# The sample tile as tile 16 of 33 instead of tile 32, with the five engines' orders written as tables

## The diff under test

The sample tile becomes tile 16, and prompt tiles 16 to 31 become tiles 17 to 32. The planner and its due times go, and five literal lists take its place. A prompt tile behind the sample tile finds its keys and values by its ordinal, which leaves the sample tile out; the sample tile's own keys and values take a ring slot all the same. The prompt mask in the score banks is written again after tile 16 (`um`), the convolution history is carried past tile 16, the cache loads are spread over GpSimd's list, and two waits are added (square_f on rf, rf on fin). The host puts the input rows and takes the output rows in the new order. All matmuls keep their shapes and number.

```diff
@@ head of the file
-SAMPLE = 32
+SAMPLE = 16
...
+KEPT = [SAMPLE, NT - 4, NT - 3, NT - 2, NT - 1]
+
+
+def ordinal(n):
+
+    return n - 1 if n > SAMPLE else n
...
 def keeps(n):
-    return n >= NT - 5
+    return n in KEPT
...
+def earlier_reader(n):
+
+    if n == SAMPLE + 1:
+        return SAMPLE
+    if ordinal(n) < RING:
+        return None
+    return n - 3 if n == SAMPLE + 2 else n - 2
...
-ORDERS, START, END, TURNS, EV_USES = make_plan()
-PE_ORDER, ACT_ORDER, DVE_ORDER, POOL_ORDER, SP_ORDER = (ORDERS[e] for e in ("PE", "ACT", "DVE", "POOL", "SP"))
+PE_ORDER = order("""
...
+    g_14.1 p_14 V_16 p_14.1 Pb_17 Pa_17 Pq_17 S_16.2 wo_15 wo_15.1 st_16 S_16.3 Pk_17 Pk_18 Ph_18 Pc_18 V_16.1 S_17 Pq_18 g_15 p_15 g_15.1 p_15.1 Pb_18 S_17.1 Ph_19 Pc_19 V_16.2 Pv_17 S_17.2
+    V_16.3 Pz_17 Pa_18 S_17.3 V_17 Pq_19 Pk_19 V_17.1 Pb_19 V_17.2 S_18 wo_16 wo_16.1 st_17 V_17.3 Pv_18 S_18.1 Pa_19 Pv_19 Pz_18 S_18.2 V_18 g_16 g_16.1 p_16 S_18.3 p_16.1 wo_17 wo_17.1 S_19
+    Pq_20 st_18 V_18.1 Pk_20 Ph_20 S_19.1 V_18.2 V_18.3 Pz_19 Pa_20 Pc_20 S_19.2 g_17 p_17 g_17.1 Pv_20 V_19 p_17.1 S_19.3 V_19.1 wo_18 Pb_20 V_19.2 S_20 wo_18.1 Pz_20 S_20.1 Pk_21 Pq_21 V_19.3
+    Ph_21 st_19 Pa_21 g_18 Pc_21 st_20 S_20.2 p_18 V_20 g_18.1 p_18.1 Pb_21 S_20.3 wo_19 V_20.1 Pv_21 S_21 wo_19.1 Pq_22 V_20.2 Pz_21 S_21.1 V_20.3 Pv_22 Ph_22 Pc_22 S_21.2 Pk_22 g_19 Pa_22 V_21
+    st_21 S_21.3 Pb_22 g_19.1 p_19 V_21.1 p_19.1 S_22 V_21.2 wo_20 Pq_23 wo_20.1 Pz_22 S_22.1 Pk_23 Ph_23 V_21.3 S_22.2 Pc_23 Pa_23 Pv_23 S_22.3 V_22 V_22.1 g_20 p_20 Pb_23 S_23 g_20.1 wo_21
+    V_22.2 V_22.3 p_20.1 S_23.1 st_22 wo_21.1 Pz_23 Ph_24 Pc_24 S_23.2 V_23 Pk_24 Pa_24 Pq_24 Pb_24 S_23.3 g_21 V_23.1 g_21.1 p_21 p_21.1 S_24 wo_22 V_23.2 Pv_24 st_23 wo_22.1 S_24.1 V_23.3 Ph_25
...
+    V_29.2 S_30 Pz_29 Pa_30 V_29.3 Pc_30 S_30.1 g_27 g_27.1 p_27 S_30.2 p_27.1 Pk_31 wo_28 st_29 wo_28.1 V_30 S_30.3 V_30.1 Pq_31 Pb_30 V_30.2 S_31 Pz_30 Pv_31 Ph_31 Pc_31 V_30.3 S_31.1 wo_29
+    Pa_31 Pb_31 wo_29.1 S_31.2 st_30 Pq_32 Pk_32 S_31.3 V_31 V_31.1 g_28 p_28 Ph_32 S_32 V_31.2 Pc_32 Pv_32 V_31.3 S_32.1 Pz_31 g_28.1 S_32.2 V_32 wo_30 p_28.1 wo_30.1 V_32.1 st_31 S_32.3 g_29
+    Pa_32 Pb_32 Pz_32 V_32.2 V_32.3 g_29.1 p_29 wo_31 st_32 wo_31.1 p_29.1 g_30 wo_32 wo_32.1 p_30 g_30.1 p_30.1 g_31 p_31 g_31.1 p_31.1 g_32 p_32 g_32.1 p_32.1
+""")
+DVE_ORDER = order("""
...
+    m_15.1 sz_15 y_14 m_15.2 m_15.3 u_16 m_15.4 ys_14 m_15.5 gm_13 m_15.6 gm_13.1 m_15.7 rd_15 taps_16 sa_16 sm_0 m1_14 fin_13 m1_14.1 v_16 m_16 b_16 y_15 m_16.1 sz_16 u_17 taps_17 gm_14 m_16.2
+    m_16.3 gm_14.1 ys_15 sa_17 b_17 m_16.4 m_16.5 fin_14 m1_15 m1_15.1 m_16.6 rd_16 m_16.7 um_0 m_17 u_18 m_17.1 gm_15 gm_15.1 taps_18 m_17.2 b_18 m_17.3 fin_15 u_19 m_17.4 v_17 m_17.5 y_16 sz_17
...
+POOL_ORDER = order("""
+    rx_0 rx_1 rx_2 rx_3 hist_0 hist_1 rx_4 hist_2 rr_0 hist_3 rr_1 rm_0 rr_2 pT_0 pT_1 rm_1 gf_0 gx_0 gx_0.1 hist_4 rf_0 rm_2 gx_1 gx_1.1 rx_5 pT_2 cv_0.1 rf_1 rr_3 gx_2 gx_2.1 rx_6 rf_2 pT_3 rm_3
+    hist_5 rr_4 pT_4 rx_7 ck_3 gx_3 hist_6 gx_3.1 rf_3 pT_5 rm_4 ck_1 rr_5 rx_8 ck_0.1 gx_4 hist_7 gx_4.1 rf_4 rm_5 rx_9 gx_5 pT_7 gx_5.1 rr_6 rf_5 pT_6 hist_8 rm_6 rx_10 hist_9 rr_7 cv_2.1 gx_6
+    ck_2 rm_7 gx_6.1 rf_6 pT_8 rr_8 gx_7 gx_7.1 pT_9 rf_7 hist_10 rx_11 cv_0 rm_8 hist_11 rr_9 ck_2.1 gx_8 rx_12 gx_8.1 ck_0 rf_8 rm_9 rr_10 gx_9 rx_13 gx_9.1 hist_12 cv_3 pT_10 rf_9 rm_10 rr_11
+    hist_13 gx_10 rx_14 rm_11 gx_10.1 rf_10 pT_12 pT_11 ck_1.1 hist_14 rr_12 gx_11 gx_11.1 rx_15 rf_11 rm_12 hist_15 pT_13 cv_1 rr_13 gx_12 rx_16 gx_12.1 rf_12 cv_3.1 rm_13 rr_14 gx_13 gx_13.1
+    cv_2 pT_14 cv_1.1 rx_17 ck_3.1 rf_13 rm_14 hist_16 ck_0.2 ck_3.3 hist_17 ck_1.2 ck_0.3 ck_3.2 rx_18 rr_15 cv_2.2 ck_2.2 ck_1.3 ck_2.3 gx_14 gx_14.1 pT_16 rf_14 pT_15 rm_15 cv_1.2 cv_1.3 cv_3.2
+    rx_19 gx_15 cv_0.2 hist_18 cv_0.3 cv_2.3 cv_3.3 gx_15.1 rf_15 rr_16 rm_16 rr_17 rx_20 gx_16 hist_19 pT_17 gx_16.1 rf_16 rm_17 rr_18 gx_17 pT_18 hist_20 rx_21 gx_17.1 pT_19 rm_18 rf_17 rr_19
+    rx_22 gx_18 gx_18.1 rf_18 rm_19 hist_21 rr_20 rx_23 gx_19 gx_19.1 hist_22 rf_19 pT_20 rm_20 pT_21 rr_21 hist_23 rx_24 gx_20 gx_20.1 rf_20 pT_22 rr_22 rm_21 rx_25 gx_21 gx_21.1 rf_21 rr_23
...
-    return 128 * max(0, 4 - n)
+    return 0 if n == SAMPLE else 128 * max(0, 4 - ordinal(n))
...
-                if n in (0, SAMPLE):
-                    PE.wait_ge(s_mask, 2 if n else 1)
+                if n in (0, SAMPLE, SAMPLE + 1):
+                    PE.wait_ge(s_mask, {0: 1, SAMPLE: 2, SAMPLE + 1: 3}[n])
...
-                if n >= RING:
-
-                    ACT.wait_ge(s_S, 4 * (n - 1))
+                if earlier_reader(n) is not None:
+                    ACT.wait_ge(s_S, 4 * earlier_reader(n) + 4)
                 bank = bank_of(("P", n, "k"))
-                c = 128 * (n % RING)
+                c = 128 * (ordinal(n) % RING)
                 S_.copy(out=KT[:, :, c:c + 128], in_=bank[:].rearrange("p (j t) -> p j t", t=128)).then_inc(s_k, 1)
...
+                ACT.wait_ge(s_rf, n - 1)
...
             def mask():
-
-                DVE.wait_ge(s_xTd, GROUP)
                 V_.memset(scores_ps[64:128, :, 0:64], MASK)
                 V_.memset(scores_ps[0:64, :, 576:640], MASK).then_inc(s_mask, 1)
+
+            def mask_prompt():
+
+                DVE.wait_ge(s_xTd, GROUP)
+                mask()
+
+            def mask_prompt_again():
+
+                DVE.wait_ge(s_exp, 8 * SAMPLE + 8)
+                mask()
 
...
             def history(n):
 
-                if n == SAMPLE:
-                    POOL.wait_ge(s_u, n + 1)
-                    G_.tensor_copy(out=cso[:, 8:40].rearrange("p (j s t) -> p j s t", s=4, t=2), in_=u[:, n % 2].rearrange("p j (s t) -> p j s t", t=34)[:, :, :, 32:34]).then_inc(s_cso, 1)
+                POOL.wait_ge(s_u, n + 1)
+                if n == NT - 1:
+                    G_.tensor_copy(out=cso[:, 0:8].rearrange("p (j t) -> p j t", t=2), in_=u[:, n % 2, :, 128:130]).then_inc(s_cso, 1)
                     return
                 POOL.wait_ge(s_taps, n)
-                POOL.wait_ge(s_u, n + 1)
-                if n < SAMPLE - 1:
-                    G_.tensor_copy(out=u[:, (n + 1) % 2, :, 0:2], in_=u[:, n % 2, :, 128:130]).then_inc(s_hist, 1)
-                else:
-                    G_.tensor_copy(out=cso[:, 0:8].rearrange("p (j t) -> p j t", t=2), in_=u[:, n % 2, :, 128:130]).then_inc(s_cso, 1)
+                if n == SAMPLE - 1:
                     POOL.wait_ge(s_small, 16)
-                    streams = u[:, (n + 1) % 2].rearrange("p j (s t) -> p j s t", t=34)
+                    streams = u[:, SAMPLE % 2].rearrange("p j (s t) -> p j s t", t=34)
                     G_.tensor_copy(out=streams[:, :, :, 0], in_=scu[:, :, :, 0])
                     G_.tensor_copy(out=streams[:, :, :, 1], in_=scu[:, :, :, 1]).then_inc(s_hist, 1)
+                elif n == SAMPLE:
+                    prompt = u[:, (SAMPLE + 1) % 2]
+                    G_.tensor_copy(out=prompt[:, :, 0:2], in_=prompt[:, :, 128:130]).then_inc(s_hist, 1)
+                    streams = u[:, SAMPLE % 2].rearrange("p j (s t) -> p j s t", t=34)
+                    G_.tensor_copy(out=cso[:, 8:40].rearrange("p (j s t) -> p j s t", s=4, t=2), in_=streams[:, :, :, 32:34]).then_inc(s_cso, 1)
+                else:
...
+                    POOL.wait_ge(s_fin, n - 1)
...
-        m["xa"] = np.concatenate([x_prompt[c], x_sample[own].reshape(128, 1024)], axis=0)
-        p = np.concatenate([p_prompt[0, c], p_sample[0, own].reshape(128, 256)], axis=0)
+        first = 128 * SAMPLE
+        m["xa"] = np.concatenate([x_prompt[c, :first], x_sample[own].reshape(128, 1024), x_prompt[c, first:]], axis=0)
+        p = np.concatenate([p_prompt[0, c, :first], p_sample[0, own].reshape(128, 256), p_prompt[0, c, first:]], axis=0)
```

More of the change, by code:

```diff
@@ L77 @@
-WARM = 16
-LOADER = "SP"
-TAKES = {"X": 0.45, "P": 1.79, "S": 0.56, "V": 0.29, "st": 0.16, "wo": 1.73, "g": 1.73, "p": 0.43,
[4 rows of a table removed]
[L86 to L92, removed]
-BEFORE = {"Tx": 0.95, "TQ": 0.95, "Ty": 0.95, "Tm": 0.95}
@@ L94 @@
-AFTER = {"x": 2.0, "L": 3.6, "Tx": 0.87, "TQ": 0.85, "Ty": 0.87, "Tm": 1.3, "ystore": 1.1, "pT": 3.0}
-LATER = 1.2
-ENGINE = {}
[L97 to L100, removed]
-READ_BY = {"q": "q", "k": "k", "v": "v", "a": "sa", "h": "h", "c": "u", "b": "b", "z": "sz", "st": "rd", "wo": "m1", "g": "t", "p": "gm"}
+LOADER = "SP"
@@ L105, in keeps @@
+WARM = 16
+KEPT = [SAMPLE, NT - 4, NT - 3, NT - 2, NT - 1]
+def ordinal(n):
+    return n - 1 if n > SAMPLE else n
 def keeps(n):
-    return n >= NT - 5
+    return n in KEPT
 def kv_index(n):
-    return n - (NT - 5)
+    return KEPT.index(n)
+def earlier_reader(n):
[4 more added lines that the diff above has]
+    return n - 3 if n == SAMPLE + 2 else n - 2
 def tenant(c):
     return max((b for b in range(c) if PLACE[b] == PLACE[c]), default=None)
-def takes(u):
-    what, n, j = u
-    t = TAKES.get(what, 0.5)
-    if what == "W":
-        return {"DVE": 0.39, "ACT": 0.61}[CAST_BY[n]] if n < 64 else {"DVE": 0.66, "ACT": 1.04}[CAST_BY[n]]
```

(193 more changed lines are left out.)

168 lines of the change are left out of this document (66 added, 102 removed), and 17 rows, old and new, of tables (EDGE, TAKES).

## The computation

```python
def prompt_layer(x, p, ...):
    xn = rmsnorm(x, norm_in)
    h, bg, cg, zc, q, k, v, za = project_in(xn, w_in)          # 1024 -> 8 x 512
    u = cg * h
    u_ext = jnp.pad(u, ((0, 0), (CONV_W - 1, 0), (0, 0)))
    yc = bg * short_conv(u_ext, conv_w, S) * jax.nn.silu(zc)   # 3 taps, causal
    ...                                                        # keys: own chunk of 64 and 8 before
    ya = band_attention(qc, k_band, v_band, rel, valid, rel_bias).reshape(B, S, D_ATT)
    ya = ya * jax.nn.silu(za)
    x = x + merge_out(yc, ya, norm_conv, norm_att, w_out)
    x = per_layer_embed(x, p, ple_norm, w_ple_gate, w_ple_proj)
    return x, k_state, v_state, conv_state                     # k, v of the last 512 frames

def sample_layer(x, p, cache_k, cache_v, conv_buf, ...):
    ...                                                        # the same projections
    u_ext = jnp.concatenate([conv_buf.astype(u.dtype), u], axis=1)
    ...
    k_all = jnp.concatenate([cache_k.astype(kh.dtype), kh], axis=1)   # 512 cached + 32 own
    v_all = jnp.concatenate([cache_v.astype(vh.dtype), vh], axis=1)
    ya = band_attention(qh, k_all, v_all, rel, None, rel_bias).reshape(B, S, D_ATT)
    ...                                                        # merge and embedding as above
```

## The kernel as it stood

| | |
|---|---|
| time, median of 3 | 953.75 us (953.27 to 955.64) |
| span of the profiled execution, slowest core (the profile gives no other time of it) | 947.2 us |
| spans of the 8 cores | 937.2 to 947.2 us |
| mean granted TensorE clock, by core | 0.968 to 0.977 |
| TensorE matmul busy | 876.2 us (92%) |
| VectorE busy | 647.8 us (68%) |
| ScalarE busy | 588.5 us (62%) |
| GpSimd busy | 243.5 us (26%) |

### Profiler output for the unedited kernel

One profiled execution on the slowest core, in us unless ns is written; L12 is line 12 of the kernel. 1 busy time (PEld: TensorE's weight loads), 2 busy tenths in 40 slices (PEclk: granted clock), 3 DMA queues, 4 the chain that ended last, 5 costly groups with the idle time before them and its releaser, 6 DMA issues.

```text
span 947.2 us, 33893 instructions; the slowest of 8 cores (937.2 to 947.2 us)
## 1 busy us (share of the span) xinstructions
PE 876.2 (92%) x12992; PEld 622.0 (66%) x12992; DVE 647.8 (68%) x1263; ACT 588.5 (62%) x1175; POOL 243.5 (26%) x435
## 2 busy tenths in 40 slices
PE   2878999999999999999999999999999999998974
PEld 1766756676676677777776677777777766675631
DVE  3477677667677677777777767777777767677732
ACT  3665667566676666666666676666666666665532
POOL 2100123222332322222223332222222222221523
...
GB/s 271 308 325 263 185 106 128 121 119 127 105 139 105 139 121 130 122 127 119 132 133 133 126 149 106 124 128 115 118 133 127 120 158 131 144 77 145 134 96 78
DMA packets 271151, 134.22 MB, mean 142 GB/s; under 512 B 249360, under 2 KB 257808, under 8 KB 267792
## 3 DMA queue, kind: packets, MB, share of 16 engines
...
...
## 4 chain that ended last, share of the span: by engine, by line
PE 72%; DMA 13%; DVE 5%; issue 3%; ACT 3%; POOL 1%; SPq 1%; DVEq 0%; ACTq 0%; POOLq 0%
PE bk L597 28%; PE bk L693 10%; PE bk L592 10%; DMA PT<-Pe 6%; PE bk L680 6%; PE bk L683 6%; PE scores L632 4%; PE pv L660 3%; PE bk L703 2%; DMA late<-late 2%; PE scores L640 2%; DMA VC<-wa 2%; DMA xr<-xa 1%; ACT Pe L818 1%; DVE nm L990 1%
## 5 line engine op out<-in xcount | busy, mean ns | idle before, releaser
L597 PE MATMUL bk<-xsT,Win 128*128 128x128 bf16 x6336 | 382.7, 220 | 8.9 <-DVE Win L894 5.5
L597 PEld LDWEIGHTS bk<-xsT,Win 128*128 128x128 bf16 x6336 | 361.7, 98 | 20.3 <-issue 10.5
L818 ACT ACTIVATE Pe<-scores,nm 128x640 bf16<-128x640 f32 (+4 forms) x264 | 199.0, 757 | 126.8 <-DVE nm L990 116.7
L990 DVE TENSOR_REDUCE nm<-scores 128x1 f32<-128x640 f32 (+4 forms) x264 | 196.5, 775 | 37.1 <-PE scores L640 35.6
L693 PE MATMUL bk<-Wg,late 128*128 128x512 bf16 x528 | 127.2, 384 | 6.5 <-DMA late<-late 5.9
L592 PE MATMUL bk<-Win,xsT 128*128 128x512 bf16 x528 | 125.3, 383 | 0.4 <-DVE u L947 0.2
L1133 POOL TENSOR_TENSOR xr<-xr,gt 128x512 f32<-128x512 f32 x66 | 83.8, 1270 | 82.1 <-DVE gt L1034 80.7
L1099 POOL TENSOR_TENSOR st<-st,cst 128x1 f32<-128x1 f32 x99 | 21.2, 214 | 270.9 <-ACT late L824 125.5
L1034 DVE SCALAR_TENSOR_TENSOR gt<-gt,bk 128x512 f32<-128x512 f32 x66 | 44.9, 682 | 65.2 <-ACT gt L835 63.4
L693 PEld LDWEIGHTS bk<-Wg,late 128*128 128x128 bf16 x528 | 49.6, 99 | 60.6 <-issue 11.9
L1022 DVE SCALAR_TENSOR_TENSOR xr<-bk,st,xr 128x512 f32<-128x512 f32 x66 | 49.4, 748 | 52.2 <-PE bk L683 52.2
...
## 6 DMA issues: line engine op xcount, KB each, us to landing
...
Wg<-wa SPq DMA_DIRECT2D x8, 1024.0 KB, 17.4
Wout<-wa SPq DMA_DIRECT2D x6, 1024.0 KB, 15.4
...
VC<-wa SPq DMA_DIRECT2D x5, 1024.0 KB, 14.3
...
PT<-Pe SPq DMA_TRANSPOSE x132, 3.8
```

Source lines behind the costliest of these rows:

```text
L597: i = T_.matmul(bank[:, 128 * j:128 * j + 128], lhsT=Win[:, d, f:f + 128], rhs=X[:, d, :], start=(d == 0), stop=(d == 7), skip_group_check ...
L818: S_.activation(out=Pe[:, j % 2, lo // 128:5, e, :], in_=scores_ps[:, e, lo:640].rearrange("p (b k) -> p b k", k=128), func=AF.Exp, bias=n ...
L990: V_.tensor_reduce(out=nm[:, n % 2, h:h + 1], in_=scores_ps[:, e, keys_from(n):640], axis=mybir.AxisListType.X, op=ALU.max, negate=True).t ...
```

## A guess before measuring

The prediction took TensorE to bound the steady part, but not the end, and summed waits: 953.75 us less 8.4 us at the end plus 1.5 us in the middle, about 947 us, 8 times in 10 between 939 and 954.

## Measured

Faster: a run takes 0.65% less time than it did.

The changed kernel took 947.24 us (median of 20) against 953.19 us (median of 20 on the same chip): ratio 0.9935, 95% interval 0.9916 to 0.9955, so about 6 us faster.

The account below looks back on a forecast made before the run.

Parts of the forecast that it names:

- The term of the end: End of the kernel: with a prompt tile last, shorter waits for probability transposes and keys take off 8.4 us.
- 5.7 us: End: final transpose of the probabilities lands after 3.8 us instead of 9.5 us, away from cached-value loads.
- 2.7 us at the keys: End: the sample tile's scores waited 2.7 us for its keys; most of that goes.
- The term of the middle: Middle, around the moved sample tile: loads, second mask and narrow instructions leave 1.5 us of new waits.
- the ground given for the 1.5 us: Middle: TensorE can fill with projections of tiles 17 to 19, and the DMA engines have 0.29 free.
- The rival to a slower time: Middle: attention falls behind, TensorE stands for two 7.2 us load landings, about 960 us; slower given 0.13.

## Review

### Why the time fell by 6 us: the predicted total was met by luck

**The main cause of the gain is the start, which the prediction left out.** The prediction spoke of the end and the middle only. With the new order of the first 148 us alone, and the sample tile still last, the kernel took 936.04 us against 949.31 us, ratio 0.9858. With everything new but the start it was 1.4% slower than before. The gain of 6 us is a gain of 13 us in the start less some 7 us lost behind it (0.9935 against 0.9858, each against the kernel before on its own chip). With the new start TensorE's idle time, as the mean of eight cores, fell by 12.2 us, 9.3 of them in the first 100 us.

**How the start gains.** The weights, 25 chunks of 1 MB, arrive and are cast over the first 100 us or so at a DMA share of 0.91 to 1.02, and TensorE can only use what has been cast. The old lists first load a bias table and x of tiles 2, 1 and 3, then x of tile 0: the first square of x starts at 14.7 us, against 6.8 us with tile 0's x first. That is worth nothing by itself. With only the first DMA issues changed the ratio was 0.9994, because TensorE then waited 9.1 us for the last casts of q's weights. With the whole head new, casts of q's weights ahead of the bias table, and the load of the norm's gain behind the weights, 7 us were gained. The rest is the order behind it, worth about as much again. The old one goes on to v, h and c of single tiles as soon as q and k have been used for some. With the new head in front of it, it ran into weights not yet cast: TensorE waited 8.0 us in one piece between 25 and 50 us. The new one does q, k and v of all of tiles 0 to 3 first, so each piece of weight that arrives feeds four tiles' projections; this reading comes from the lists and the waits, and no run takes it apart from the rest of the order. By 50 us TensorE has done 461 matmuls in place of 285, and with fewer pauses its granted clock from 25 to 50 us is 1.00 (2.4 GHz) in place of 0.81. The Trainium skill, "Perfetto Trace Analysis", section "Matmul Optimizations", says that the engine scales its power with utilization and wants matmuls back to back; these two stretches agree. With the new head and the old order behind it the clock was 0.87 at only 14.69 us of busy time, so busy time alone doesn't order the three.

**The term of the end had the right direction, and its larger part was priced too high.** The prediction took 8.4 us off the end: 5.7 us because the last transposes of the probabilities would no longer share the DMA engines with cached loads, and 2.7 us at the keys. The idle time in the last 100 us fell by 6.4 us, from 23.1 to 16.7 us, and it fell alike in every kernel with the sample tile in the middle and the new end (16.1 to 16.9 us), so the direction was right. The sharing named for the 5.7 us was a smaller part of it. The kernel before without any cached load was 3.3 us faster (1.6 to 5.0), and its last 100 us lost only 1.9 us of idle time, though TensorE's wait for those transposes had fallen from 6.5 to 0.8 us; waits of 3.5 us for another transpose and of 3.3 us for the keys stood there. The wait for the keys did go with a prompt tile last, so it hangs on the tile and the order, not on the loads. A wait for a transfer was priced as if nothing else were nearly as late. In the chain of waits of the kernel before, VectorE fills the time from 885 to 896 us, just ahead of that transpose, with the sample tile's twelve tap operations, gates of other tiles and row maxima. That this, the keys and the end's new order make the other 4.5 us is argued from the trace; no run takes them apart.

**The term of the middle was far too small.** The prediction put 1.5 us there, on the ground that TensorE has projections to fill with and the DMA engines 0.29 free. Idle time between 400 and 550 us rose from 0.4 to 7.7 us. With the cached loads taken out of the changed kernel it was 2.5 us, and the kernel was 5 us faster than with them (0.9881 against 0.9935). So in idle time the loads cost 5.2 us in the middle against 1.9 us at the end; in time it is 5 us against 3.3 us, which the intervals don't tell apart. The step that failed is the ground given for the 1.5 us, that fillers and a mean DMA share of 0.71 leave room. Head pairs 2 and 3 can only load once pairs 0 and 1 have been read, so 13 of the 32 loads start between 450 and 500 us. The share there is 0.98 (0.68 without the loads), and TensorE, which had no spare time in the steady part of the kernel before, is busy for 44.69 of the 50 us (48.11 without them).

**What the loads do there is not only to fill the DMA engines.** On the slowest core TensorE's largest wait near the sample tile, 2.9 us for the transpose of yb (y scaled, for the output projection), goes back to VectorE. The scaling of y that feeds this transpose took 3.47 us in place of 0.55 us, while GpSimd issued cached loads and then ran two residual adds. The transpose itself landed after 4.8 us, against up to 4.6 us in the kernel before, where nothing waited. The cores tell the two apart: on the four where this scaling took 3.3 to 4.0 us the wait was 2.6 to 3.2 us, on the other four, with 0.54 us, it was 0.2 to 0.9 us, although the transpose landed there after 5.3 to 7.8 us. Without the loads the scaling took at most 0.64 us between 400 and 550 us on every core. The crowded DMA engines show in smaller waits: 1.5 us for the scaled rows, whose transpose landed after 5.6 us in place of 3.0 us, and 1.5 us for a cached load itself. How the 5.2 us divide between the two ways, no run shows.

**What stayed open.** The idle time from 100 to 400 us rose too, from 9.1 to 14.2 us, where the sample tile has not come yet. With the old order from 148 to 340 us it was 10.4 us, which points at the new tables; in the time that run's gain (0.9919) isn't told from the changed kernel's 0.9935. The mean span of the eight cores over the executions behind each ratio was 933.9 us against 938.9 us, on another chip, so the tables of that stretch may cost up to 5 us. Of the 7.7 us of idle time in the middle, 2.5 us stay without the loads, against 0.4 us in the kernel before; the second mask, the narrow instructions and the new order are not told apart.

**The rival to a slower time** (TensorE stands for two 7.2 us landings of cached loads in the middle, 960 us) had the right stretch and about twice the size. Its landings were a small part: the wait for a cached load near the sample tile was 1.5 us on the slowest core and at most 2.0 us on any. With the old start the kernel did take 963.88 us, but in that run the largest rise of idle time lay between 100 and 400 us, ahead of the sample tile (19.0 us against 9.1 us in the kernel before), so it doesn't bear the rival out.

The predicted 947 us was met by 947.24 us by luck: a gain of 13 us that was not looked for stood against a loss between the first and the last 100 us that was priced at 1.5 us and measured 14.7 us of idle time (29.9 against 15.2 us).
